# First weight slab of a two-layer trunk: its rounded part ahead of two transposes, then one tile of positions at a time

## The edit

TensorE transposes tiles 0 and 1 only, then runs the 16 products of the rounded first slab with them, then transposes tiles 2 and 3, then runs the 8 products with the slab's rest. Tiles 2 and 3 then meet the slab one after the other, each as soon as its two parts are set (128 columns, 24 products each), where they met it together before (256 columns, 24 products). The loop over slabs leaves out slab 0.

```diff
-            for i in range(TILES):
+            for i in range(2):
                 pe.wait_ge(x_loaded[i], 16)
                 turn_x(0, i)
 
...
             for k in range(KD):
                 pe.matmul(ps[0][:, 0:2 * P], first_hi[:, k, :], xt_hi[:, k, 0:2 * P], start=(k == 0), stop=False)
                 pe.matmul(ps[0][:, 0:2 * P], first_hi[:, k, :], xt_lo[:, k, 0:2 * P], start=False, stop=False)
+            for i in range(2, TILES):
+                pe.wait_ge(x_loaded[i], 16)
+                turn_x(0, i)
             slab_ready(0)
             for k in range(KD):
                 pe.matmul(ps[0][:, 0:2 * P], first_lo[:, k, :], xt_hi[:, k, 0:2 * P], start=False, stop=(k == KD - 1))
+            for i in range(2, TILES):
+                pe.wait_ge(xt_set, 2 * (i + 1))
+                last = columns(0, 0, (i, i + 1))
+            last.then_inc(w_used, 1)
...
-            pe.wait_ge(xt_set, 2 * TILES)
-
             for c in range(CC):
                 slab = S_IN + 2 * c
                 if c >= 2:
                     pe.wait_ge(a_set, c - 1)
-                for j in range(2):
+                for j in range(0 if c else 1, 2):
                     slab_ready(slab + j)
-                    columns(slab + j, 2 * (c % 2) + j, (2 if c + j == 0 else 0, TILES)).then_inc(w_used, 1)
+                    columns(slab + j, 2 * (c % 2) + j).then_inc(w_used, 1)
```

## The program it belongs to

```python
def conv_sgu_mixer(x, w_in, conv_w, ...):
    h = x @ w_in                                   # 1024 -> 2048
    a_val = h[..., :CONV_CH]
    a_gate = h[..., CONV_CH:2 * CONV_CH]
    z = h[..., 2 * CONV_CH:]
    a = a_val * jax.nn.sigmoid(a_gate)
    a = depthwise_causal_conv(a, conv_w) + conv_b
    ...
    return jnp.concatenate([a, g], axis=-1) @ w_out

def reference(x, ...):
    for layer in range(DEPTH):
        h = conv_sgu_mixer(x, ...) if layer % 2 == 0 else dilated_attention_mixer(x, ...)
        x = layer_norm(DN_ALPHA * x + h, ...)
        x = layer_norm(DN_ALPHA * x + swiglu(x, ...), ...)
    return x
```

## Baseline

| | |
|---|---|
| time, median of 3 runs | 1370.34 us (1370.0 to 1370.53) |
| profiled execution, own time | 1370.82 us |
| its span in the profile | 1369.0 us |
| TensorE busy (PE) | 1355.4 us, 99% |
| VectorE, ScalarE, GpSimd busy | 65%, 45%, 33% |
| chain of waits | TensorE 97% |

### Profiler output for the unedited kernel

One profiled execution on the slowest core, in us unless ns is written; L12 is line 12 of the kernel. 1 busy time (PEld: TensorE's weight loads), 2 busy tenths in 40 slices (PEclk: granted clock), 3 DMA queues, 4 the chain that ended last, 5 costly groups with the idle time before them and its releaser, 6 DMA issues.

```text
span 1369.0 us, 20672 instructions
## 1 busy us (share of the span) xinstructions
PE 1355.4 (99%) x8121; PEld 1208.5 (88%) x8121; DVE 887.1 (65%) x1122; ACT 615.3 (45%) x959; POOL 451.1 (33%) x218
## 2 busy tenths in 40 slices
PE   8999999999999999999999999999999999999997
PEld 7887899999988889888888888888889999998886
DVE  3997698888856355677433665724159888885445
ACT  4465555555542454333433434434255555554233
POOL 4785600000054454344443332444260000005443
PEclk9999999999999999999999999999999999999999
DMA  9323223343453323332442322254122334335321
GB/s 269 93 94 92 63 78 108 92 122 92 112 167 95 105 62 93 93 93 84 132 124 67 88 82 73 77 164 130 47 62 78 107 92 122 92 113 164 96 74 62
DMA packets 181961, 138.72 MB, mean 101 GB/s; under 512 B 8789, under 2 KB 162153, under 8 KB 181896
## 3 DMA queue, kind: packets, MB, share of 16 engines
q1 hardware_dynamic: 175272, 133.52, 33.3%
q10 hardware_dynamic: 6624, 4.29, 1.3%
HBM read 133.56 MB, written 4.24 MB: 101 GB/s over the span
## 4 chain that ended last, share of the span: by engine, by line
PE 97%; DVE 1%; DMA 1%; ACT 1%; SPq 0%; issue 0%; DVEq 0%
PE pq L940 10%; PE pq L939 10%; PE pq L937 10%; PE pq L712 9%; PE pq L714 9%; PE pq L713 9%; PE pq L734 8%; PE pq L735 8%; PE pq L736 8%; PE pq L1130 3%; PE pq L1131 3%; PE pq L1129 3%; PE pq L1108 1%; PE pq L1067 1%; PE pq L1080 1%; PE pq L1101 1%
## 5 line engine op out<-in xcount | busy, mean ns | idle before, releaser
L618 POOL TENSOR_TENSOR w_lo<-stage,w_hi 128x1024 fp32r<-128x1024 f32 x154 | 374.5, 2441 | 873.9 <-ACT w_hi L1201 873.8
L1201 ACT ACTIVATE w_hi<-stage 128x1024 fp32r<-128x1024 f32 x156 | 161.6, 1056 | 238.2 <-PE pq L736 164.8
L712 PE MATMUL pq<-xt_hi,w_hi 128*128 128x512 f32 (+1 forms) x624 | 228.4, 366 | 0.5 <-DVE xt_lo L1653 0.4
L714 PE MATMUL pq<-xt_hi,w_lo 128*128 128x512 f32 (+1 forms) x624 | 225.2, 361 | 0.0
L713 PE MATMUL pq<-xt_lo,w_hi 128*128 128x512 f32 (+1 forms) x624 | 225.1, 361 | 0.0
L940 PE MATMUL pq<-xt_hi,w_lo 128*128 128x256 f32 x632 | 178.9, 283 | 0.0
L939 PE MATMUL pq<-xt_lo,w_hi 128*128 128x256 f32 x632 | 178.9, 283 | 0.0
L937 PE MATMUL pq<-xt_hi,w_hi 128*128 128x256 f32 x632 | 178.8, 283 | 0.0
L712 PEld LDWEIGHTS pq<-xt_hi,w_hi 128*128 128x128 f32 x624 | 117.9, 189 | 19.5 <-DVE xt_lo L1653 1.2
L714 PEld LDWEIGHTS pq<-xt_hi,w_lo 128*128 128x128 f32 x624 | 117.8, 189 | 18.0
L937 PE MATMUL pq<-xs_hi,w_hi 128*128 128x256 f32 x472 | 133.6, 283 | 0.0
(11 more groups left out here) (261 smaller groups left out, 2808.4 us busy)
## 6 DMA issues: line engine op xcount, KB each, us to landing
stage<-in_od_w_qkv_dram SPq DMA_DIRECT2D x72, 512.0 KB, 3.9
stage<-in_ffn_w_gate_dram SPq DMA_DIRECT2D x44, 512.0 KB, 4.9
stage<-in_ffn_w_up_dram SPq DMA_DIRECT2D x44, 512.0 KB, 3.9
stage<-in_ffn_w_down_dram SPq DMA_DIRECT2D x44, 512.0 KB, 3.5
stage<-in_ev_w_in_dram SPq DMA_DIRECT2D x16, 512.0 KB, 5.7
stage<-in_ev_w_out_dram SPq DMA_DIRECT2D x8, 512.0 KB, 3.6
stage<-in_od_w_out_dram SPq DMA_DIRECT2D x8, 512.0 KB, 3.9
x_res<-in_x_dram SPq DMA_DIRECT2D x4, 512.0 KB, 6.2
```

The source lines that it names most:

```text
L618: pool.tensor_tensor(w_lo[slab % RING][:, :], w_stage[slab % RING][:, :], w_hi[slab % RING][:, :].bitcast(F32), ALU.subtract).then_inc(w_l ...
L712: pe.matmul(o, hi[:, k, :], x_hi, start=(k == 0), stop=False)
L714: last = pe.matmul(o, lo[:, k, :], x_hi, start=False, stop=(k == KD - 1))
L1201: act.activation(w_hi[slab % RING][:, :], w_stage[slab % RING][:, :], ACT.Copy).then_inc(w_hi_ready, 1)
```

## Forecast, written ahead of the run

The prediction took TensorE, busy for 99% of the span, to bound the kernel. Narrow products add 1.9 us and shorter waits give back 0.5 us, in sum 1.4 us more, for 1371.8 us, range 1369.3 to 1377.2.

## On the chip

The kernel needs nearly the same time, 0.14% more.

| | before | after |
|---|---|---|
| time, median of 21 executions | 1368.73 us (1368.37 to 1370.53) | 1370.76 us (1370.16 to 1372.32) |
| ratio | | 1.0014, interval 1.0008 to 1.002 |
| profiled execution, own time | 1370.82 us | 1370.78 us |

The account below looks back on a forecast made before the run.

Parts of the forecast that it names:

- The price of the narrow products: First slab, tiles 2 and 3: 48 products of 128 columns at 0.10 us replace 24 of 256, adding 1.9 us.
- The nearest row: Trace row of plain float32 products with 128 columns, 0.10 us a record, used to price the narrow rounded products.
- What the order gives back: TensorE's early waits for x: about 0.2 us less before tile 2, 0.34 us before tile 3 filled; some 0.5 us.
- The strongest case against: First slab's narrow rounded products take two records, 0.20 us each: 6.7 us more, 1376.5 us; chance of slower 0.45.
- The clock: TensorE's granted clock falls to 0.52 before 15.2 us, then returns to 1.00; the fall was expected to stay.
- The case for faster: Near the start the clock does not fall, saving up to 1.7 us, about cancelling the addition; chance of faster 0.07.
- the start value: Whole kernel before the change: 1370.34 us, from three executions, to which the forecast change was added.
- the step of 1.4 us: First 25 us on TensorE: 1.9 us added and 0.5 us given back, 1.4 us slower in sum.

## Afterwards

### Why the prediction was right, and which of its terms were off

The main cause of the 2.0 us is that tiles 2 and 3 meet the first slab one after the other, 48 products of 128 columns in place of 24 of 256 (the split). A rounded product with its own weights starts 0.111 us after the last one when it has 128 columns, and 0.12 when it has 256, so 48 narrow ones take 5.33 us where 24 wide ones take 2.88: 2.45 us more. With that split alone, in the old order, the kernel took 1371.42 us against 1368.94, 2.5 us more. TensorE is busy for 99% of the span, and the addition reached the end nearly whole, as the forecast had it.

- **The price of the narrow products** was put at 1.9 us, from plain float32 products that start 0.10 us apart a record. The direction and the mechanism were right; the term was too small by 0.55 us, because the rounded products start 0.111 us apart. The nearest row was only near.
- **What the order gives back** was put at 0.5 us, the wait for x before tile 3 (0.34 us) and 0.2 us of the wait before tile 2. In the trace of the kernel after, TensorE waits for x before neither tile, but how much that is worth is not shown. The medians leave about 0.45 us for it (the whole change cost 2.03 us over its before, the split alone 2.48 over its own), and the interval of either difference is over 1.5 us wide. The start itself moves by more than that: TensorE began to transpose tile 2 at 10.47 us in the trace of before and at 9.64 in that of the split alone, which up to there has the code of before. Not told in the forecast was that the order by itself gave back nothing that could be measured: with the new order and the products left at 256 columns the kernel took 1369.82 us against 1368.94 (interval of the ratio 0.9996 to 1.0014, so a loss isn't certain), and TensorE stood for 0.9 us until the last part of tile 3 was set. The split takes that wait away, for 2.45 us.
- **The strongest case against**, narrow rounded products in two records at 0.20 us, did not come about: each is one record, 0.111 us.
- **The clock** was expected to fall to half near the start after the change as in the profiled execution of before. This step missed, since the fall is not a fixed part of either kernel. The profiled execution after has the clock at 1.00 in every stretch of its first 34 us. Before, 8 of 21 executions lie in an upper group some 1.6 us higher, and after, 7 of 21 some 1.4 us; of such executions two are traced, one of before and one of the old order with the split, and both show the fall. With the idle time ahead of tile 2's transposes filled by products that nothing reads, none of 11 lay there, and the traced one kept 1.00 from 10.2 to 15.2 us. Since both kernels have such executions in like numbers, it moved the difference little: lower group against lower group it is 2.1 us.
- **The case for faster**, a clock that does not fall, with up to 1.7 us to gain, was seen in the profiled execution after, and the kernel was still the slower one. Most executions of before do not pay that price either, so there was little to gain.
- **The time** of 1371.8 us lies 1.0 us above the measured 1370.76, and that it lies so near is in part luck, as two misses partly cancel: the start value, 1370.34 us from three executions that all lay in the upper group, was 1.6 us above the median of 21, and the step of 1.4 us was 0.6 under the measured 2.0.

What sets the 0.111 us is argued, not shown. With 64 columns the starts are 0.11 us apart too, so it is not the columns that stream through; at half clock they are 0.213 us apart, so it goes with TensorE's clock. What each product has in common is a load of 128x128 weights, and no run here changed its size. The Trainium skill, in "TensorE: Matmul & The Clock Gate", section "LDWEIGHTS (loading the stationary operand)", gives the load a time that goes with the weights' columns, about columns / 1.2 ns; for 128 columns that is an estimate of 107 ns. The 111 ns at full clock agree with it; the 213 ns at half clock are twice the estimate, and there the measurement decides.

### What to carry to other kernels

Before a product is cut in two along its columns to begin earlier, count the products: where each brings its own weights, one of 128 columns cost nearly what one of 256 did (0.111 and 0.12 us), so the cut nearly doubles the bill and has to save a longer wait than that. Here it removed a wait of 0.9 us for 2.45 us. And compare medians before traces where a stretch of low clock comes and goes: one trace of each kernel showed equal times for two kernels 2 us apart.

### What the runs showed of the hardware

- Float32r products (the rounded ones) with their own 128x128 weights start 0.111 us apart with 128 and with 64 columns, 0.12 with 256; at half clock they start 0.21 us apart with 64 and with 256.
- The granted clock fell from 1.00 to 0.50 without idle time just ahead of it: with 96 products of 64 columns in place of the 48 of 128, TensorE had no gap from 9.6 us on, the products of 64 columns ran back to back from 14.3 us, and the clock fell at 19.7. It was back at 33.3, under products of 512 columns that began at 29.7. In the traced execution of the kernel after, 48 products of 128 columns over 5.3 us did not bring it down.
